# Two of eight depthwise-convolution tiles as vector multiply-adds, in a two-block transformer kernel

**Profiler page.** One profiled execution on the slowest core, in us unless ns is written; L12 is line 12 of the kernel. 1 busy time (PEld: TensorE's weight loads), 2 busy tenths in 40 slices (PEclk: granted clock), 3 DMA queues, 4 the chain that ended last, 5 costly groups with the idle time before them and its releaser, 6 DMA issues.

```text
span 1057.3 us, 16530 instructions
## 1 busy us (share of the span) xinstructions
PE 1024.1 (97%) x7102; PEld 887.9 (84%) x7102; DVE 660.0 (62%) x730; ACT 511.3 (48%) x587; POOL 70.5 (7%) x84
## 2 busy tenths in 40 slices
PE   7999999999999999999999999999999999999997
PEld 5996778888888887988989898899558978988886
DVE  5566567766768756767877546253579765444444
ACT  6467454443436434654454445454567454443434
POOL 0000300000000000000010000000147000000000
PEclk9999999999999999999999999999999999999999
DMA  6642448766665765357688555323000344545541
GB/s 262 210 161 80 146 152 276 241 212 246 221 228 187 238 217 202 134 202 282 259 304 296 194 191 204 117 80 120 0 1 2 130 170 179 199 166 192 186 172 40
DMA packets 34045, 187.68 MB, mean 178 GB/s; under 512 B 3776, under 2 KB 8128, under 8 KB 15296
## 3 DMA queue, kind: packets, MB, share of 16 engines
q1 hardware_dynamic: 25920, 155.66, 41.9%
q0 software_dynamic: 7200, 27.27, 7.5%
q10 hardware_dynamic: 864, 3.88, 1.0%
HBM read 181.09 MB, written 1.05 MB: 172 GB/s over the span
## 4 chain that ended last, share of the span: by engine, by line
PE 87%; DVE 5%; ACT 4%; DMA 2%; issue 1%; DVEq 0%; SPq 0%; ACTq 0%
PE PS L275 12%; PE PS L276 12%; PE PS L277 12%; PE PS L598 11%; PE PS L600 11%; PE PS L599 11%; PE PS L1084 3%; DMA raw<-wstream 2%; PE PS L631 1%; PE PS L325 1%; PE PS L327 1%; PE PS L326 1%; DVE w_lo L262 1%; ACT w_hi L258 1%; PE PS L1313 1%
## 5 line engine op out<-in xcount | busy, mean ns | idle before, releaser
L262 DVE TENSOR_TENSOR w_lo<-raw,w_hi 128x2048 fp32r<-128x2048 f32 x139 | 318.3, 2292 | 204.0 <-ACT w_hi L258 203.8
L258 ACT ACTIVATE w_hi<-raw 128x2048 fp32r<-128x2048 f32 x141 | 269.1, 1910 | 174.4 <-PE PS L277 93.6
L598 PE MATMUL PS<-w_hi,a_hi 128*128 128x512 f32 x512 | 203.9, 398 | 0.0
L600 PE MATMUL PS<-w_hi,a_lo 128*128 128x512 f32 x512 | 200.6, 392 | 0.0
L599 PE MATMUL PS<-w_lo,a_hi 128*128 128x512 f32 x512 | 200.5, 392 | 0.0
L275 PE MATMUL PS<-a_hi,w_hi 128*128 128x256 f32 (+1 forms) x512 | 155.0, 303 | 0.4 <-DVE a_lo L460 0.4
L276 PE MATMUL PS<-a_lo,w_hi 128*128 128x256 f32 (+1 forms) x512 | 151.8, 296 | 0.0
L277 PE MATMUL PS<-a_hi,w_lo 128*128 128x256 f32 (+1 forms) x512 | 151.6, 296 | 0.0
L275 PE MATMUL PS<-h_hi,w_hi 128*128 128x256 f32 x528 | 149.6, 283 | 0.4 <-DVE h_lo L784 0.4
L277 PE MATMUL PS<-h_hi,w_lo 128*128 128x256 f32 x528 | 149.5, 283 | 0.0
L276 PE MATMUL PS<-h_lo,w_hi 128*128 128x256 f32 x528 | 149.5, 283 | 0.0
(11 more groups left out here) (338 smaller groups left out, 1239.0 us busy)
## 6 DMA issues: line engine op xcount, KB each, us to landing
raw<-wstream SPq DMA_DIRECT2D x142, 1024.0 KB, 4.8
modraw<-wmod POOLq DMA_DIRECT2D x48, 512.0 KB, 4.9
U<-CU SPq DMA_DIRECT2D x32, 142.0 KB, 4.3
cst<-cst ACTq DMA_DIRECT2D x1, 1632.0 KB, 10.5
mlw<-mlw ACTq DMA_DIRECT2D x1, 1280.0 KB, 5.7
X<-xT SPq DMA_DIRECT2D x2, 512.0 KB, 5.4
CROW<-crow POOLq DMA_DIRECT2D x1, 1024.0 KB, 5.2
CTX<-ctxT POOLq DMA_DIRECT2D x1, 1024.0 KB, 8.5
```

The source lines that it names most:

```text
L258: nc.scalar.activation(w_hi[:, slot, :], raw[:, rslot, :], ACT.Copy).then_inc(S("hi_done"), 1)
L262: dve.tensor_tensor(w_lo[:, slot, :], raw[:, rslot, :], w_hi[:, slot, :].bitcast(F32), ALU.subtract).then_inc(S("lo_done"), 1)
L598: nc.tensor.matmul(out, a_hi[:, k, src, ts], wh, start=k == 0, stop=False, skip_group_check=True)
L600: i = nc.tensor.matmul(out, a_lo[:, k, src, ts], wh, start=False, stop=k == KT - 1, skip_group_check=True)
```

**Timings so far.**

| what | us |
|---|---|
| median of 3 runs | 1059.05 (1058.82 to 1059.51) |
| the profiled execution, its own time | 1059.16 |
| its span, first to last instruction | 1057.3 |
| PE busy | 1024.1 (97%) |
| DVE busy | 660.0 (62%) |
| ACT busy | 511.3 (48%) |
| mean granted clock of PE | 0.993 |

**Reference program.**

```
def conformer_conv(h, w_pw1, b_pw1, w_dw, b_dw, ln_g, ln_b, w_pw2, b_pw2):
    a = h @ w_pw1 + b_pw1
    u = a[..., :D_MODEL] * jax.nn.sigmoid(a[..., D_MODEL:])
    u = lax.conv_general_dilated(u, w_dw[:, None, :].astype(u.dtype), window_strides=(1,),
                                 padding=[(CONV_WIDTH - 1, 0)], ..., feature_group_count=D_MODEL) + b_dw
    uf = u.astype(jnp.float32)
    mu = jnp.mean(uf, axis=-1, keepdims=True)
    var = jnp.mean(jnp.square(uf - mu), axis=-1, keepdims=True)
    u = ((uf - mu) * lax.rsqrt(var + EPS) * ln_g + ln_b).astype(h.dtype)
    return jax.nn.silu(u) @ w_pw2 + b_pw2
def swiglu(h, wg, wu, wd):
    return (jax.nn.silu(h @ wg) * (h @ wu)) @ wd
...
    c_act = jax.nn.silu(c)
        sh1, sc1, g1, sh2, sc2, g2 = jnp.split((c_act @ w_mod[l] + b_mod[l])[:, None, :], 6, axis=-1)
```

**Change tried.**

- Tiles 0 and 1 of the convolution are no longer made by PE but by DVE: 31 multiply-adds each (`tap`), alternately into two partial sums (HN and SQ), then one addition. They stand at the end of each step of the loop: 2, 3, 4, 13, 13, 13, 14 of them in steps 1 to 7 (`TAPS_BY`). Tiles 2 to 7 stay on PE, now with no conv in steps 2 and 3. The transfers of tiles 0 and 1 into U4 go.
- PE sums tiles 2 to 6 first, then waits for all taps, adds tiles 0 and 1, and only then runs conv(7).
- Rows 32 to 39 move from the convolution stage to the second feed-forward, which now has rows 32 to 63.
- The token sums of both feed-forwards stand in the middle of gate_up(u0 + 1).
- In the first feed-forward ACT does `hi(u0 + 2)` ahead of the norm factor, the gates ahead of `hi(u0 + 3)`, and silu of CROW behind both.
- ACT makes the attention factors ahead of the copy of the last unit; PE makes the keys of head 0 ahead of the Fourier product, and waits for the queries' norm only later.
- The count that ACT waits for before the layer norm's silu has another name (ln_n becomes ln_d), with the same place.

```diff
+ON_DVE = 2
+TAPS_BY = (0, 2, 5, 9, 22, 35, 48, 62)
...
                 for t in range(2):
+                    if t and middle:
+                        middle()
...
                 gate_up(u0, u0 % SLOTS, 0, 4, None, True)
-                norm_tokens_pe(pe, norm)
-                gate_up(u0 + 1, (u0 + 1) % SLOTS, 1, 4, None, True)
+                gate_up(u0 + 1, (u0 + 1) % SLOTS, 1, 4, None, True, lambda: norm_tokens_pe(pe, norm))
...
-            hi(act, u0 + 2)
-            hi(act, u0 + 3)
-            if folded:
-                act.wait_ge(S("norm_rs"), 2 * f + 2)
-            gates(u0 + 1, 4, 0)
+            if f == 0:
+                act.wait_ge(S("norm_rs"), 2)
+                gates(u0 + 1, 4, 0)
+                hi(act, u0 + 3)
+                act.wait_ge(S("crow_loaded"), 16)
+                nc.scalar.activation(CROW, CROW, ACT.Silu).then_inc(S("crow_done"), 1)
+            else:
+                hi(act, u0 + 2)
+                hi(act, u0 + 3)
+                if folded:
+                    act.wait_ge(S("norm_rs"), 2 * f + 2)
+                gates(u0 + 1, 4, 0)
...
             conv(6)
-            for k in range(KT - 1):
-                pe.wait_ge(S("cv_read"), k + 1)
-                i = nc.tensor.matmul(PS[:, 6, 0:T], ones, HN[:, k, :], start=k == 0, stop=k == KT - 2)
+            for k in range(ON_DVE, KT - 1):
+                pe.wait_ge(S("cv_read"), k + 1 - ON_DVE)
+                nc.tensor.matmul(PS[:, 6, 0:T], ones, HN[:, k, :], start=k == ON_DVE, stop=False)
+            pe.wait_ge(S("cv_tap"), ON_DVE * (TAPS + 1))
+            for k in range(ON_DVE):
+                i = nc.tensor.matmul(PS[:, 6, 0:T], ones, HN[:, k, :], start=False, stop=k == ON_DVE - 1)
             i.then_inc(S("ln_sum"), 1)
             conv(7)
...
-            folded_act(act, 1, after=SILU, units=U_OUT1)
-            act.wait_ge(S("crow_loaded"), 16)
-            nc.scalar.activation(CROW, CROW, ACT.Silu).then_inc(S("crow_done"), 1)
+            folded_act(act, 1, after=SILU, units=U_OUT1, last=U_FFN[0] + 2)
...
+            def tap(n):
+                k, j = n // TAPS, n % TAPS
+                sums = (HN[:, k, :], SQ[:, 6 + k, :])
+                out, moved, w = sums[j % 2], CU[:, k, j:j + T], prm("wdw", 32 * k + j)
+                if j >= 2:
+                    dve.wait_ge(S("cv_tap"), k * (TAPS + 1) + j - 1)
+                    i = dve.scalar_tensor_tensor(out, moved, w, out, ALU.mult, ALU.add)
+                elif j == 1:
+                    i = dve.tensor_scalar(out, moved, w, None, ALU.mult)
+                else:
+                    dve.wait_ge(S("cu_done"), k + 1)
+                    i = dve.tensor_scalar(out, moved, w, prm("bdw", k), ALU.mult, ALU.add)
+                i.then_inc(S("cv_tap"), 1)
+                if j == TAPS - 1:
+                    dve.wait_ge(S("cv_tap"), (k + 1) * (TAPS + 1) - 1)
+                    dve.tensor_tensor(sums[0], sums[0], sums[1], ALU.add).then_inc(S("cv_tap"), 1)
+
             lo(dve, U_PW1 + 2)
             for k in range(KT):
                 scaled(k)
                 if k < 2:
-                    taps_laid(k)
-                else:
-                    mod_rows(dve, 30 + k)
+                    taps_laid(ON_DVE + k)
                 gate(k)
                 if k:
                     lo(dve, U_PW1 + k + 2)
-                if k >= 2:
+                if k >= ON_DVE + 2:
                     taps_laid(k)
-            mod_rows(dve, 38)
-            mod_rows(dve, 39)
+                if k:
+                    for n in range(TAPS_BY[k - 1], TAPS_BY[k]):
+                        tap(n)
...
-            ffn_dve(dve, 1, folded=True, mods=40,
+            ffn_dve(dve, 1, folded=True, mods=32,
...
                     table(LN_EXP)
+                    nc.scalar.activation(RS2[:, 512:1024], PS[:, 7, :], ACT.Ln, scale=1.0 / 128, bias=prm_eps)\
+                        .then_inc(S("ml_ln"), 1)
+                    nc.scalar.activation(RS2[:, 0:T], PS[:, 6, 0:T], ACT.Ln, scale=1.0 / 256, bias=prm_eps)\
+                        .then_inc(S("ml_ln"), 1)
...
+            pe.wait_ge(S("ml_n"), 1)
+            pe.wait_ge(S("in2_read"), 10)
+            ml_keys(0, 5)
             pe.wait_ge(S("in2_read"), 11)
```

More of the change, by code:

```diff
@@ L582, in ffn_pe, with gate_up @@
             turns = (PAIRS - 1) // 2
-            def gate_up(u, slot, part, bank, j, first=False):
+            def gate_up(u, slot, part, bank, j, first=False, middle=None):
                 pe.wait_ge(S("lo_done"), u + 1)
@@ L813, in ffn_dve @@
             lo(dve, u0 + 2)
-            lo(dve, u0 + 3)
-            products(4, 0)
+            if f == 0:
+                products(4, 0)
+                lo(dve, u0 + 3)
+            else:
+                lo(dve, u0 + 3)
+                products(4, 0)
             row(0)
@@ L870, in packed @@
                 sp.wait_ge(S("cu_done"), k + 1)
-                if k >= 4:
-                    sp.wait_ge(S("conv_done"), k - 3)
+                if k >= ON_DVE + 4:
+                    sp.wait_ge(S("conv_done"), k - 3 - ON_DVE)
                 for g in range(4):
@@ L1076, in conv @@
             def conv(k):
[L1078 to L1081, removed]
+                pe.wait_ge(S(f"u4_loaded{k % 4}"), 64 * (k // 4 + (k % 4 >= ON_DVE)))
+                pe.wait_ge(S("w4_built"), k + 1 - ON_DVE)
+                if k >= ON_DVE + 4:
+                    pe.wait_ge(S("cv_read"), k - 3 - ON_DVE)
                 for q in range(8):
@@ L1158, in _, with ml_keys @@
                         .then_inc(S("ml_ss"), 1)
+            pe.wait_ge(S("mlw_loaded"), 16)
+            uq = mlw[:, 0:1536].rearrange("p (k n) -> p k n", k=2)
+            ukv = mlw[:, 1536:2560]
+            def ml_keys(h, b):
+                nc.tensor.matmul(PS[:, b, :], ukv[:, h * P:(h + 1) * P], CKN, start=True, stop=True)\
+                    .then_inc(S("ml_k"), 1)
+            pe.wait_ge(S("ml_n"), 1)
+            pe.wait_ge(S("in2_read"), 10)
+            ml_keys(0, 5)
             pe.wait_ge(S("in2_read"), 11)
@@ L1168, in _ @@
             i.then_inc(S("fn_mm"), 1)
[L1170 to L1177, removed]
             def ml_queries(blocks):
@@ L1196, in _ @@
             i.then_inc(S("fn_mm"), 1)
+            pe.wait_ge(S("ml_n"), 2)
             ml_queries(range(4))
@@ L1585, in _ @@
                     ctx_squares(act)
-                if j >= 3:
+                if j >= ON_DVE + 3:
                     conv_read(j - 3)
@@ L1705, in _ @@
                     table(LN_EXP)
+                    nc.scalar.activation(RS2[:, 512:1024], PS[:, 7, :], ACT.Ln, scale=1.0 / 128, bias=prm_eps)\
+                        .then_inc(S("ml_ln"), 1)
+                    nc.scalar.activation(RS2[:, 0:T], PS[:, 6, 0:T], ACT.Ln, scale=1.0 / 256, bias=prm_eps)\
+                        .then_inc(S("ml_ln"), 1)
+                    act.wait_ge(S("ml_ln"), 1)
+                    nc.scalar.activation(RS2[:, 512:1024], RS2[:, 512:1024], ACT.Exp, scale=-0.5)\
+                        .then_inc(S("ml_rs"), 1)
+                    act.wait_ge(S("ml_ln"), 2)
+                    nc.scalar.activation(RS2[:, 0:T], RS2[:, 0:T], ACT.Exp, scale=-0.5).then_inc(S("ml_rs"), 1)
                 act.wait_ge(S("unit_done"), u + 1)
@@ L1721, in _, with ml_keys @@
                                          PS[:, b, :], ACT.Copy).then_inc(S("in2_read"), 1)
[L1722 to L1728, removed]
+            def ml_keys(h):
+                act.wait_ge(S("ml_k"), h + 1)
+                nc.scalar.activation(KN[:, h, :], PS[:, (5, 3, 0, 1)[h], :], ACT.Copy).then_inc(S("ml_k_read"), 1)
+            ml_keys(0)
             act.wait_ge(S("fn_mm"), 1)
             nc.scalar.activation(FC, banks(0, 2), ACT.Copy).then_inc(S("fn_act"), 1)
[L1732 to L1736, removed]
             ml_keys(1)
@@ L2048, in without @@
                                   ALU.subtract).then_inc(S("ln_d"), 1)
-            dve.wait_ge(S("cv_read"), 7)
+            dve.wait_ge(S("cv_tap"), ON_DVE * (TAPS + 1))
+            dve.wait_ge(S("cv_read"), 7 - ON_DVE)
             dve.wait_ge(S("ln_a"), 1)
@@ L2191, in _ @@
             dve.wait_ge(S("ml_rs"), 1)
+            dve.scalar_tensor_tensor(CKN, CKV[:, 0, :], prm("kvg"), RS2[:, 512:1024], ALU.mult, ALU.mult)\
+                .then_inc(S("ml_n"), 1)
+            dve.wait_ge(S("ml_rs"), 2)
             for k in range(2):
@@ L2431, in _packed_taps @@
     w = np.concatenate([w, np.zeros((32 - TAPS, D), np.float32)])
-    return w.reshape(8, 4, KT, 4, 32).transpose(4, 1, 2, 3, 0).reshape(P, 256)
+    packed = w.reshape(8, 4, KT, 4, 32).transpose(4, 1, 2, 3, 0).reshape(P, 256)
+    plain = [w[:, k * P:(k + 1) * P].T for k in range(ON_DVE)]
+    return np.concatenate(plain + [packed[:, 32 * ON_DVE:]], 1)
 def _constants():
```

22 lines of the change are left out of this document (10 added, 12 removed).

**Forecast.** PE was taken to bound the kernel, with 87% of the chain that ended last. Terms -3.3 + 4.7 + 2.5 + 2.7 + 1.4 + 0.5 - 2.3 = +6.2 on 1059.16 us gave 1065.3, range 1060.5 to 1069.5.

**Effect.** The edit hardly moved the run time (+0.45%).

The changed kernel takes 1064.69 us, the median of 8 executions (1062.70 to 1066.95), beside 1059.53 for the kernel before in the same session (8 executions). The ratio is 1.0045, 95% interval 1.0035 to 1.0055: slower by 5.2 us. The forecast was 1065.3.

The account below looks back on a forecast made before the run.

Parts of the forecast that it names:

- first feed-forward: Start of the first feed-forward: sums meet folded squares, so PE's stretch falls from 9.99 to 6.73 us; 3.3 us less.
- convolution stage without clock: Convolution stage: DVE's steps of 11.58 us bring the mean to 416.6, where it was at 411.92; 4.7 us more.
- its clock: Convolution stage: clock falls after PE's idle time of about 11 us; 2.5 us more, bounds 1.8 and 6.8.
- second feed-forward, start: Start of the second feed-forward: later sums delay w_lo of u0 + 2 to 462.93, PE waits from 460.24; 2.7 us more.
- clock behind it: Second feed-forward: PE's pause at the start risks a clock fall; 1.4 us more, four fifths of 1.8.
- last row: Second feed-forward: last modulation row ahead of the last h_lo makes a wait with a restart; 0.5 us more.
- attention: Start of attention: keys 0 made during ACT's copy, second Fourier product earlier; 2.3 us less, bounds nothing and 2.4.
- The rival in which the taps fit under PE: Convolution stage: DVE's step at most PE's 9.53 us, no long idle time; -7.2, 1052 us in all; chance 0.10.
- The mean's copy some 13 us behind PE's five sums: Convolution stage: a sign expected in the profile, the mean's copy some 13 us after PE's five sums.
- The rivals in which a tap costs more: Convolution stage: taps 0.60 apart give 1078 us, 0.79 apart 1089; chance together 0.08, of which the second 0.02.
- I add 1.4: Second feed-forward, start: 1.4 us added for a clock fall after PE's wait for w_lo, as a 1.47 us idle time brought.
- The clock behind the taps: Convolution stage: slower clock for PE's work after the wait for the taps; 2.5 us more, bounds 1.8 and 6.8.

Follow-up runs that it names:

- sums_early2: The changed kernel with the token sums of the second feed-forward ahead of unit u0 + 1 again: 1060.06 us, 1.0011 against the kernel before.
- gaps: The changed kernel with one tap between scaled tile and gate and three between gate and w_lo in each step: 1056.75 us, 0.9975 against the kernel before.
- warm: The changed kernel with 34 products of zeros on PE ahead of the wait for the taps: 1065.83 us, 1.0059 against the kernel before.
- no_conv: The changed kernel without the taps on DVE and the moved rows, all other edits kept: 1058.01 us, 0.9984 against the kernel before.
- one: The changed kernel with one convolution tile on DVE (31 taps) and seven on PE: 1053.95 us, 0.9946 against the kernel before.
- conv7_first: The changed kernel with the last conv ahead of the wait for the taps: 1061.51 us, 1.0020 against the kernel before.
- conv_only: The kernel before with only the taps on DVE and the rows moved: 1067.2 us, 1.0068 against the kernel before.
- two_all: The changed kernel with taps in DVE's gaps, second feed-forward's sums ahead of unit u0 + 1, last conv ahead of the tap wait: 1051.04 us, 0.9913.
- one_all: The changed kernel with one DVE tile, taps in the gaps, second feed-forward's sums early, last conv ahead of the tap wait: 1053.16 us, 0.9943.
- one_gaps_early2: The changed kernel with one DVE tile, taps in the gaps, second feed-forward's sums ahead of unit u0 + 1: 1050.41 us, 0.9909.

**Why the prediction was right.**

The terms, in us, as the two profiled executions give them when the same event is followed from stage to stage:

| term | predicted | measured | read from |
|---|---|---|---|
| first feed-forward | -3.3 | -3.9 | w_lo of step 1, 347.33 for 351.27; 0.5 came ahead of the stage |
| convolution stage without clock | +4.7 | +3.9 | mean's copy, 413.01 - 411.92 = 1.1, less -3.9, less 1.1 for slow sums |
| its clock | +2.5 | +3.0 | two sums 2.0 for 0.92 from start to start, conv 5.55 for 3.66 |
| second feed-forward, start | +2.7 | +2.7 | 465.92 - 460.24 = 5.7, less the 3.0 so far |
| clock behind it | +1.4 | 0 | granted clock 1.00 |
| last row | +0.5 | +0.6 | stage behind it later by 6.25, less 5.7 |
| attention | -2.3 | -2.3 | 750.01 - 746.01 = 4.0, less 6.3 |
| clock in attention | none | +1.5 | 776.27 and what follows |
| sum | +6.2 | +5.5 | |

*The first feed-forward* gained 3.5 in its own stage, where 3.3 was predicted. The other 0.5 goes mostly with the fall of the clock near 104, which stands in the profile of the kernel before and in that of `sums_early2` (0.57 from 104 to 108), not in the changed kernel's; no part of the change touches that place.

*The convolution stage* went as the prediction said, and for its reason. DVE's steps are 11.56 against 11.58 predicted, and 11.81 with tile 0's last addition against 12.08, a tap 0.395 against 0.397. The rival in which the taps fit under PE fell on ACT's order, as argued, and `gaps` shows that this was the right point: with taps in that idle time the stage does pay. The term is 0.8 too large. The taps end 0.55 us sooner than worked out; the two products that open a tile are plain multiplies and come 0.32 and 0.26 behind one another, not 0.397. The two sums and the hand-over took 1.1 instead of 1.3, once the 1.1 of slow clock is taken off.

The idle time of PE is 11 us as foreseen, but not in one piece. That 3.5 of it would be a wait for ACT's reads was not foreseen; it costs nothing, since the taps come 7.4 us later. "The mean's copy some 13 us behind PE's five sums" is therefore wrong as it was put: it is 9.6 behind the last of them, and 14.7 behind the first two.

The rivals in which a tap costs more are excluded by the same rows: not 0.60 and not 0.79 apart. The Trainium skill, Vector Engine (DVE) Microarchitecture Reference, "Points that are easy to get wrong", gives half rate for two SBUF sources wider than bf16. The taps are of this kind and come 0.395 us apart, where half rate would be about 0.79: the measurement disagrees, and it decides.

*The clock behind the taps* is between the bounds, 3.0 for 2.5.

*The second feed-forward* started as worked out: w_lo was to start at 460.68 on the clock of before, which is 463.7 with the shift of 3.0, and started at 463.57. The step that failed in the profile is "I add 1.4". In this execution no fall followed. Over many executions something of the term may be left: the order of the sums is worth 3.6 to 4.3 us by three pairs of ratios, and its wait is 2.7. What lies over 2.7 is 0.9 to 1.6, inside the interval of each pair. That it is time at the lower clock is not shown. Of the six profiles with this wait of 2.44 us two have a fall behind it (`warm` and `gaps`) and four have none (the changed kernel, `no_conv`, `one` and `conv7_first`). The mean granted clock over all executions is higher with the early sums in each of the three pairs, by 0.0009, 0.0013 and 0.0012, which points that way, but each of these differences is only one to two times its standard error.

The Trainium skill, TensorE: Matmul & The Clock Gate, "Why this matters for your kernels", warns of a fall behind gaps of over about 3 us and names no shorter ones. The changed kernel's profile agrees with it behind 2.44 us, and that of `warm` disagrees behind the same 2.44.

*Attention and the last row* were right to 0.1. The 1.5 us of slow clock in attention have no cause that was found. Nothing in the change touches that place. All 13 profiles have the same two waits ahead of it, of 0.77 and 1.47 us, and eight show a fall behind them; the kernel before, `conv_only`, `sums_early2`, `two_all` and `one_all` show none. So the sum came out near by luck in part: a term of 1.4 was missing where it was put, and one of 1.5 was nowhere in the sum. Without the fall in attention the profiled execution would have taken 1063.4.

What remains open is why the clock falls behind a wait in one execution and not in the next. These runs don't settle it.

**What to carry to other kernels.**

Work that is moved to an engine with idle time has to stand in the idle time. DVE was only 62% busy, but its idle time in a step was of two kinds: 3.04 us at the end, waiting for PE, and some 1.9 to 2.1 in the middle, between an instruction and ACT's answer to it, partly filled by a modulation row. The 13 taps at the step's end, 5.1 us, used up the first, and the 2.0 that were left over lengthened the step (11.56 for 9.53), while the second stood unused. So count one step of the receiving engine in order, with its waits, against the step of the engine that sets the pace; four taps moved within the step were worth 7.4 us here (0.70% by the ratios), and half the work was worth 10.5 (0.99%). A small change of order that puts a reduction later behind a product should be checked for each place it is used in: what gained 3.5 us in the first feed-forward cost 2.7 by the trace and some 4 by the ratios in the second, where nothing had waited.

**What was not expected of the hardware.**

- The granted clock's falls lie in different places in profiles of kernels that run a stretch alike. In `warm`, where one was removed (1.7 us gained at the place), another of 1.6 us stands 50 us later, behind a wait that has none in the changed kernel's profile. The executions of the kernel before in all sessions had a mean granted clock between 0.993 and 0.998, those of the change between 0.987 and 0.992, and those of `one_gaps_early2` 0.996 to 0.998.
- A wait of 2.44 us was followed by a fall in `warm` and in `gaps`, and not in the changed kernel. In the kernel before a wait of 1.47 us was followed by a fall at 147, and one of the same 1.47 us at 771 was not. The length of the wait alone does not say.
- Two accumulators written in turns are enough on DVE: each tap waits for the one two before, and 0.395 us apart is what rows with no such dependence show.
